# Attention on 8 cores: the value product with the probabilities stationary, accumulated by query

**Profiler page.** One profiled execution on the slowest core, in us unless ns is written; L12 is line 12 of the kernel. 1 busy time (PEld: TensorE's weight loads), 2 busy tenths in 40 slices (PEclk: granted clock), 3 DMA queues, 4 the chain that ended last, 5 costly groups with the idle time before them and its releaser, 6 DMA issues. The chain is left out here.

```text
span 2723.4 us, 46366 instructions; the slowest of 8 cores (2708.9 to 2723.4 us)
## 1 busy us (share of the span) xinstructions
PE 2393.8 (88%) x13416; PEld 1096.4 (40%) x13416; DVE 1196.5 (44%) x2651; ACT 1742.5 (64%) x2572; POOL 530.3 (19%) x441
## 2 busy tenths in 40 slices
PE   2588888887956899999999999999988779999999
PEld 1254444444422334344443444444333335444444
DVE  4444555554754413131331322333334446776676
ACT  0465666665435799999999999899888614111111
POOL 0112444342022000324232132130000011121110
PEclk8698888888978899999999999999999889999999
DMA  8999999993622101121201111110004053122203
GB/s 229 207 203 198 212 210 210 196 213 94 169 73 53 30 1 28 49 49 47 52 26 45 36 34 40 38 52 3 20 20 119 8 155 88 47 71 54 58 5 124
DMA packets 284421, 242.91 MB, mean 89 GB/s; under 512 B 208546, under 2 KB 241842, under 8 KB 283860
## 3 DMA queue, kind: packets, MB, share of 16 engines
q1 hardware_dynamic: 264660, 195.63, 30.0%
q0 software_dynamic: 19520, 44.31, 7.1%
HBM read 189.34 MB, written 25.45 MB: 79 GB/s over the span
## 5 line engine op out<-in xcount | busy, mean ns | idle before, releaser
L1915 ACT ACTIVATE PT<-bk 128x1024 bf16<-128x1024 f32 x1168 | 1138.7, 1024 | 157.9 <-PE bk L1769 97.7
L1769 PE MATMUL bk<-MQ,KTx 128*128 128x512 bf16 x2176 | 656.2, 382 | 24.8 <-DVE MQ L2066 15.6
L1788 PE MATMUL bk<-PT,Vreg 128*128 128x512 bf16 x2176 | 643.6, 379 | 11.0 <-DVE osb L2001 9.6
L588 PE MATMUL bk<-Wkv,xT 128*128 128x512 bf16 (+1 forms) x1024 | 239.4, 386 | 98.1 <-DMA xT<-xn 81.4
L1788 PEld LDWEIGHTS bk<-PT,Vreg 128*128 128x128 bf16 x2176 | 208.3, 97 | 283.1 <-issue 43.5
L2291 ACT ACTIVATE rst<-bk 128x512 f32<-128x512 f32 x128 | 76.5, 597 | 349.7 <-PE bk L2240 319.8
L1769 PEld LDWEIGHTS bk<-MQ,KTx 128*128 128x128 bf16 x2176 | 165.4, 98 | 254.4 <-issue 202.5
L2017 DVE TENSOR_SCALAR rsc<-bk 128x1 f32<-128x1 f32 x128 | 20.0, 156 | 498.7 <-PE bk L1811 487.6
L2255 PE MATMUL bk<-W2b,hid 128*128 128x512 bf16 x1024 | 222.3, 379 | 0.0
L698 ACT ACTIVATE xjunk<-Woutb 128x1024 bf16<-128x1024 f32 x128 | 135.5, 1059 | 104.6 <-DMA Woutb<-xr 90.2
L2369 DVE TENSOR_TENSOR KTx<-bk,KTx 128x512 f32<-128x512 f32 x256 | 175.8, 691 | 40.4 <-DVE KTx L2369 31.3
(11 more groups left out here) (242 smaller groups left out, 2860.7 us busy)
## 6 DMA issues: line engine op xcount, KB each, us to landing
Woutb<-xr SPq DMA_DIRECT2D x128, 512.0 KB, 5.4
wld<-w_ada POOLq DMA_DIRECT2D x64, 256.0 KB, 3.1
Vreg<-w_ff SPq DMA_DIRECT2D x32, 512.0 KB, 3.3
KTx<-xr SPq DMA_DIRECT2D x16, 512.0 KB, 5.6
out<-KTx SPq DMA_DIRECT2D x16, 512.0 KB, 2.7
KTx<-w_ada SPq DMA_DIRECT2D x2, 2048.0 KB, 22.0
xt_scr<-xT SPq DMA_DIRECT2D x16, 256.0 KB, 5.7
KTx<-w_in POOLq DMA_DIRECT2D x16, 256.0 KB, 6.8
```

Of the source, the lines that this page charges most:

```text
L588: e.matmul(o, lhsT=xT[q % 2][:, k, c0:c0 + 128], rhs=m.Wkv[:, k, 256:256 + n], start=(k == 0), stop=False)
L1769: mm = e.matmul(o, lhsT=lk, rhs=MQ[p][g][:, s_ // 16, :], start=True, stop=(mk is None))
L1788: mm = e.matmul(OB[g], lhsT=lv, rhs=PT[n % NPT][:, g * 512:(g + 1) * 512], start=(idx == 0), stop=(idx == nb - 1))
L1915: e.activation(out=PT[n % NPT][:], in_=SC[n % 2][:], func=AF.Exp).then_inc(a_e, 1)
```

**Old kernel.**

| what | value |
|---|---|
| median of 3 runs | 2725.92 us |
| span of the profiled execution, slowest core | 2723.4 us |
| TensorE matmul busy | 2393.8 us, 88% |
| ScalarE busy | 1742.5 us, 64% |
| VectorE busy | 1196.5 us, 44% |
| the exponentials of the units (L1915) | 1138.7 us busy, x1168, mean 1024 ns |
| the score matmuls (L1769) | 656.2 us busy, x2176 |
| the value matmuls (L1788) | 643.6 us busy, x2176 |
| granted TensorE clock of the slowest core, mean | 0.941 |

**Computes.**

```python
s_s = jnp.where(ok_s[:, :, None], s_s, NEG_INF)
p_s = jax.nn.softmax(s_s.reshape(B, N_KV, GQA_GROUP, Q_BLOCK, n_top * SEL_BLOCK), axis=-1)
o_s = jnp.einsum('bgrtnl,bgtnld->btgrd', p_s.astype(v_g.dtype), v_g)
...
p_w = jax.nn.softmax(s_w, axis=-1)
o_w = jnp.einsum('bgrtk,bkgd->btgrd', p_w.astype(v_w.dtype), v_w)
return gblk[..., 0:1] * o_c + gblk[..., 1:2] * o_s + gblk[..., 2:3] * o_w
```

**Change tried.** The probabilities of one head (128 keys x 128 queries) become the stationary operand and the 65 value columns the moving one: eight matmuls of 65 columns for a unit, into query-major accumulators of 260 columns for each g. A first matmul with a row of zeros opens each accumulator. The copy to `osb` and the step `outT` are gone; VectorE's `combine` reads the accumulators out of PSUM for 8 heads at once, and the next branch's values wait for it (`v_osb`). The planner's cost of values goes from 0.432 to 0.245, and the last tile's steps are ordered anew.

```diff
@@ def pe_values(e, k, u)
             if w == 0:
                 o = (s_ * 2 + g) * 66
-                lv = Vflat[:, o:o + 128]
+                rv = Vflat[:, o:o + 65]
             else:
-                o = idx * 132 + g * 66
-                lv = vwb[p][:].rearrange("p a d -> p (a d)")[:, o:o + 128]
-            mm = e.matmul(OB[g], lhsT=lv, rhs=PT[n % NPT][:, g * 512:(g + 1) * 512], start=(idx == 0), stop=(idx == nb - 1))
+                rv = vwb[p][:, idx, g * 66:g * 66 + 65]
+            if idx == 0:
+                e.matmul(OB[g][:, 0:260], lhsT=zrow[:, 0:128], rhs=zrow[:, :], start=True, stop=False)
+            for r in range(4):
+                h = 4 * g + r
+                mm = e.matmul(OB[g][:, r * 65:(r + 1) * 65], lhsT=PT[n % NPT][:, h * 128:(h + 1) * 128], rhs=rv,
+                              start=False, stop=(idx == nb - 1 and r == 3))
         mm.then_inc(p_o, 1)
@@ def dve(e)
-        def copy_out(k, w):
-
-            b = 2 * k + w
-            last = U0[k] + (len(SEL[k]) if w == 0 else NU[k])
-            e.wait_ge(p_o, last)
-            if k >= 1:
-                e.wait_ge(p_f, FI["outT", k - 1, w] + 1)
+        def combine(k, w):
+
+            p, b = k % 2, 2 * k + w
+            e.wait_ge(p_o, U0[k] + (len(SEL[k]) if w == 0 else NU[k]))
+            ov = m.pairs[2][:].rearrange("p (g c) -> p g c", g=2)[:, :, 0:260].rearrange("p g (r d) -> p g r d", d=65)
+            gv = gates[p][:, :].rearrange("p (g r b) -> p g r b", g=2, b=3)[:, :, :, 1 + w]
...
+            own(e.tensor_scalar(out=r8(0), in0=ov[:, :, :, 64], scalar1=1e-30, scalar2=None, op0=ALU.max))
+            after_own()
+            own(e.reciprocal(out=rsb[:, 8:16], in_=rsb[:, 0:8]))
+            after_own()
+            own(e.tensor_tensor(out=r8(16), in0=r8(8), in1=gv, op=ALU.mult))
+            after_own()
+            if b > 0:
+                e.wait_ge(v_at, b)
             for g in range(2):
-                e.tensor_copy(out=osb[w][g][0:65, :], in_=OB[g][0:65, :]).then_inc(v_osb, 1)
+                e.tensor_tensor(out=otmp[:, 4 * g:4 * g + 4, :], in0=ov[:, g, :, 0:64],
+                                in1=rsb[:, 16 + 4 * g:20 + 4 * g].unsqueeze(2).broadcast_to([128, 4, 64]), op=ALU.mult).then_inc(v_osb, 1)
+            e.wait_ge(v_osb, 2 * (b + 1))
+            e.tensor_tensor(out=attn[p][:], in0=attn[p][:], in1=otmp[:], op=ALU.add).then_inc(v_at, 1)
@@ def plan(), the steps beside a tile's units
-                steps = [("outT", k - 1, 0), ("outT", k - 1, 1), ("mixT", k - 1, 0)] if k >= 1 else list(LATER)
+                steps = [("mixT", k - 1, 0)] if k >= 1 else list(LATER)
```

More of the change, by code:

```diff
@@ L1446, in stage_attn @@
     rsc = sb("rsc", [128, 16], F32, st)
-    rsb = sb("rsb", [128, 16], F32, st)
-    osb = [[sb("osb%d_%d" % (w, g), [65, 512], F32, st) for g in range(2)] for w in range(2)]
-    otmp = sb("otmp", [128, 4, 64], F32, st)
+    rsb = sb("rsb", [128, 24], F32, st)
+    otmp = sb("otmp", [128, 8, 64], F32, st)
+    zrow = sb("zrow", [1, 260], BF16, st)
     Vflat = m.Vsel[:].rearrange("p a g d -> p (a g d)")
@@ L1500, in pieces @@
             return [0.15] * 4 if 2 <= n < 6 else [0.45] * 2
-        return {"outT": [0.14] * 8, "mixT": [0.2] * 4}[what]
+        return {"mixT": [0.2] * 4}[what]
     def head_pairs(k):
@@ L1512, in vector_time @@
             return 0.3 + 1.0 * len(mask_blocks(k, n))
-        return {"head": 1.5, "topk": 3.2, "outT": 3.6, "mixT": 0.9, "mod": 0.9}[what]
+        return {"head": 1.5, "topk": 3.2, "mixT": 0.9, "mod": 0.9}[what]
     def unit(k, u):
@@ L1525, in stage_attn @@
     UA, UB, UC, AHEAD, LATE, FAR = 0, 0.86, 0.6, 0.3, 0.15, 1.5
+    VALUES = 0.245
     def plan():
@@ L1544, in step_ready @@
                 r = max(r, rel["topk", k, 1])
-            if what == "outT":
-                r = max(r, osb_end[k, n])
             if what == "mixT":
-                r = max(r, rel["outT", k, 1])
+                r = max(r, rel["comb", k, 1])
             return r
@@ L1589, in plan @@
                     s, j, c, _ = side[0]
-                    if s[0] == "outT" and (s[1], 1) not in osb_end:
+                    if s[0] == "mixT" and ("comb", s[1], 1) not in rel:
                         p_ready = 1e9
@@ L1610, in plan @@
                     choice = "P"
-                elif v_ready <= pe and pe + 0.432 <= latest:
+                elif v_ready <= pe and pe + VALUES <= latest:
                     choice = "V"
@@ L1614, in plan @@
                     choice = "P"
-                elif v_ready <= p_ready and max(pe, v_ready) + 0.432 <= latest:
+                elif v_ready <= p_ready and max(pe, v_ready) + VALUES <= latest:
                     choice = "V"
@@ L1618, in plan @@
                     choice = "P"
-                elif max(pe, v_ready) + 0.432 <= latest:
+                elif max(pe, v_ready) + VALUES <= latest:
                     choice = "V"
@@ L1623, in plan @@
                 if choice == "V":
-                    pe = max(pe, v_ready) + 0.432
+                    pe = max(pe, v_ready) + VALUES
                     slot[m].append(("values", nv))
@@ L1627, in plan @@
                         w = 1 if vu == NU[vk] - 1 else 0
-                        dve = max(dve, pe + 0.25) + 1.5
+                        dve = max(dve, pe + 0.25) + 1.6
                         osb_end[vk, w] = dve
                         vec.append(("out", vk, w))
+                        dve += 0.6
+                        rel["comb", vk, w] = dve
                     nv += 1
@@ L1657, in plan @@
         return slot, before, vec
-    LAST = [("outT", NOWN - 1, 0), ("outT", NOWN - 1, 1), ("mixT", NOWN - 1, 0)]
-    USES = {"chunk": (0, 1), "outT": (0, 1), "mixT": (0,)}
+    LAST = [("mixT", NOWN - 1, 0)]
+    USES = {"chunk": (0, 1), "mixT": (0,)}
     def uses(s):
@@ L1677, in sp_load_a @@
         if k == 1:
-            e.wait_ge(g_z, 5)
+            e.wait_ge(g_z, 6)
         if k >= 2:
@@ L1705, in sp_gates @@
         if k >= 2:
-            e.wait_ge(f_rel, FI["outT", k - 2, 1] + 1)
+            e.wait_ge(v_at, 2 * (k - 1))
         e.dma_start(out=gates[p][:], in_=m.g_scr[i, :, :]).then_inc(d_lb[p], 16)
@@ L1819, in pe_mask @@
         return e.matmul(bank(n)[:, (ka % 4) * 128:(ka % 4 + 1) * 128], lhsT=mb[:, ka, :], rhs=identb[:], start=True, stop=True)
[L1821 to L1825, removed]
     def pe_mixT(e, k, j):
         if j == 0:
-            e.wait_ge(f_rel, FI["outT", k, 1] + 1)
-            e.wait_ge(v_at, 4 * (k + 1))
+            e.wait_ge(v_at, 2 * (k + 1))
         return e.transpose(out=bank(0)[:, j * 128:(j + 1) * 128],
@@ L1852, in pe_piece @@
             mm = pe_mask(e, k, n, j)
-        if what == "outT":
-            mm = pe_outT(e, k, n, j)
         if what == "mixT":
@@ L1880, in pe @@
         e.wait_ge(d_tab, 160)
+        e.wait_ge(g_z, 1)
         for s in FIRST:
@@ L1891, in pe @@
         e.wait_ge(g_wo, 16)
[L1892 to L1897, removed]
+        for i in range(2):
+            e.wait_ge(m.ff_tile[i], tile_landed(i))
+            for hf in range(2):
+                project(e, m, i, hf)
+            if i == 0:
+                for s in LAST:
+                    pe_step(e, s)
     def act_chunk(e, step):
@@ L1956, in pool @@
     def pool(e):
+        e.memset(zrow[:], 0.0).then_inc(g_z, 1)
         for g in range(2):
@@ L1991, in after_own, with r8 @@
                 e.wait_ge(v_c, done[0])
-        def copy_out(k, w):
-            b = 2 * k + w
-            last = U0[k] + (len(SEL[k]) if w == 0 else NU[k])
-            e.wait_ge(p_o, last)
-            if k >= 1:
-                e.wait_ge(p_f, FI["outT", k - 1, w] + 1)
+        def combine(k, w):
[3 more added lines that the diff above has]
+            gv = gates[p][:, :].rearrange("p (g r b) -> p g r b", g=2, b=3)[:, :, :, 1 + w]
+            def r8(o):
+                return rsb[:, o:o + 8].rearrange("p (g r) -> p g r", g=2)
+            own(e.tensor_scalar(out=r8(0), in0=ov[:, :, :, 64], scalar1=1e-30, scalar2=None, op0=ALU.max))
[6 more added lines that the diff above has]
+                e.wait_ge(v_at, b)
             for g in range(2):
-                e.tensor_copy(out=osb[w][g][0:65, :], in_=OB[g][0:65, :]).then_inc(v_osb, 1)
+                e.tensor_tensor(out=otmp[:, 4 * g:4 * g + 4, :], in0=ov[:, g, :, 0:64],
+                                in1=rsb[:, 16 + 4 * g:20 + 4 * g].unsqueeze(2).broadcast_to([128, 4, 64]), op=ALU.mult).then_inc(v_osb, 1)
+            e.wait_ge(v_osb, 2 * (b + 1))
+            e.tensor_tensor(out=attn[p][:], in0=attn[p][:], in1=otmp[:], op=ALU.add).then_inc(v_at, 1)
         def step(s):
@@ L2067, in step @@
                 ins.then_inc(f_rel, 1)
[L2068 to L2092, removed]
             if what == "mixT":
@@ L2111, in dve @@
             if s[0] == "out":
-                copy_out(s[1], s[2])
+                combine(s[1], s[2])
             else:
```

**Forecast.** The prediction took ScalarE, not TensorE, as the bound over most of the attention stage. Gains of 3, 9 and 28 us of ScalarE's idle time and 5 at the stage's end made 45 us: 2681 us, range 2656 to 2706.

**After the run.** Run time went up by 1.8%.

The change made the kernel slower: median 2773.43 us against 2725.62 us for the kernel before in the same set of runs, a ratio of 1.0176 (95% interval 1.0156 to 1.0196), 48 us more. Ratios leave out runs in which one half of the chip ran disturbed; medians of all runs include them.

What follows compares the result with a forecast made beforehand.

Steps and rivals of the forecast that it cites:

- The loop over the two score banks: Attention stage, long tiles: two exponentials take 1.93 us in a loop without values matmul, so time saved on TensorE buys nothing.
- Eight matmuls of 65 columns take 0.25 us: A unit's values on TensorE: 0.25 us instead of 0.43, freeing 0.18 us in each of 1168 units, 210 us.
- The strongest way to slower: Just-written probabilities load in 80 ns, not 31: a unit takes 1.07 us of TensorE, end near 2880 us; slower overall 0.09.
- It pays only where ScalarE waits for TensorE: ScalarE's idle of 29 us before 1100, 25 until 1700, 72 after: 3, 9 and 28 us back, 5 at stage's end.
- The term of 28 us: After 1700 us, where tiles are short and side work overfills the slots: 28 of 72 us of ScalarE idle back.
- the term of 9 us: From 1100 to 1700 us: 9 of 25 us of idle before ScalarE's exponentials come back.
- The term of 5 us: At the attention stage's end: 5 us back without the two transposed steps.

**Why the prediction was wrong.**

It forecast 2681 us, 45 us faster; the kernel took 2773, 48 us slower.

The main cause of the measured outcome is the order of the value matmuls, which the change altered through the planner's cost. With 0.245 in place of 0.432 the planner queues the values of 952 units one score unit behind their own (60 before). TensorE then waits for the exponential that is still running, does its values, and only then the scores of the unit after next, so 0.22 us enter the loop over the two score banks: 2.15 us for two exponentials instead of 1.93. With the same instructions and the values held to two units behind, the kernel took 2699.97 us, 0.988 of the kernel before; with the kernel before and only the planner's cost altered it took 1.043 of its time. The order alone turns 33 us of gain into 48 us of loss. With the instructions of the change and only the cost of 0.432 put back, the kernel was faster too, at 0.9945 of the kernel before.

- **The loop over the two score banks holds no values matmul, so TensorE's time buys nothing there.** This was the reading that mattered, and the first half of it was true of the trace before (1.93 us for two exponentials). The step that failed was to carry it over to the kernel after, where the values stand in the loop and make it 2.15 us. The diff showed the new cost in the planner and the test `max(pe, v_ready) + VALUES <= latest`; with 0.432 the values of the unit just finished missed that limit, with 0.245 they pass it. That limit lies 0.62 us before the running exponential ends. The exponential before it ended, in the planner's numbers, 0.915 us before that end, so values of 0.432 are done 0.48 us ahead and values of 0.245 are done 0.67 us ahead. From an exponential's end to the start of the one on the refilled bank the planner thus reckons 0.05 + 0.245 + 0.59 = 0.885 us, less than the 0.965 that it gives the exponential running meanwhile. In the trace the same way takes 0.15 + 0.23 + 0.59 + 0.16 = 1.13 us, while the exponential running meanwhile needs 0.92: the hand-overs of 0.15 and 0.16 us are not in the limit, and the difference is the 0.21 us for which ScalarE stands idle in each pair. The prediction costed the instructions and took the order for given.
- **Eight matmuls of 65 columns take 0.25 us.** Right: eight take 0.40 us with the latency of one (0.19), 30 ns apart, and the scores start 0.23 us after them. Value matmuls on the selected units went from 643.6 to 437.9 us busy. The transposes and the copies went as well.
- **The strongest way to slower: freshly written weights load in 80 ns each.** The wrong danger: each weight load and its matmul took 30 ns, as the 31 ns of the halo matmuls promised. The real danger was in the planner, and no sentence priced it.
- **It pays only where ScalarE waits for TensorE: 3 us back before 1100 us, 9 until 1700, 28 after, and 5 at the end.** In the kernel as changed nothing came back before the exponentials: their idle time was 43, 55 and 81 us in the three stretches, where it was 29, 25 and 72. With the values held two units behind it is 43, 21 and 37 us: 4 us back in the middle, and 35 late, of which the idle time before the exponentials of the compressed scores, 18.5 us where it was 3.7, takes 15 again. In the middle the count says more than the idle time: 608 exponentials in 600 us (568 of units, 40 of compressed scores) where there were 599 (557 and 42), so about 9 us of work, as exponentials in a run without a gap stand 0.954 us apart and not 0.967. So TensorE's time did buy a little even in the unbroken loop. (The early stretch is not like for like, as that kernel's stage began 14 us later.) From the first to the last exponential that kernel needed 1340 us against 1378, 38 us less, and its ratio says 33: below the 45 forecast. The term of 28 us was too large (about 20), and the term of 9 us came out about right, by luck: less than half of it was the idle time that it was taken from. The term of 5 us fits: from the last exponential of a unit to the end of the kernel it was 548 us before, 539 in the kernel as changed and 544 with the values two behind, though no run tells whether the missing transposes did it. The early and late waits of TensorE for the next tile's loads (35.9 us in that kernel, up to 8.6 us each) are new, since side steps come up earlier; planning those steps 8 us later in the kernel as changed cut such waits from 28.8 to 4.9 us and brought about 13 us at most. What they cost with the values two behind was not run.

With the cost of 0.432 back, most values stand three units behind, and the median, 2715.39 us, was 15 us above the one with values two behind; its trace has 30.0 us of waits for VectorE's combine at the branch ends against 6.8, but nothing was run that isolates it.

**What to carry to other kernels.**

When an engine's order comes from a planner, a changed cost is a change of order; count where things land before pricing the instructions, and run the new form in the old order as the first experiment. In a queue served in order, work that depends on the newest result must stand behind the work that feeds the bottleneck, even if it is short: 0.23 us of values ahead of the scores cost 81 us, more than twice the 33 us that the change gained with the values two behind. Between two double-buffered engines, write out the loop with its hand-overs: a planner's slack must hold them, not only the busy times.

**What the runs showed of the hardware.**

- 128x128 bf16 weights that ScalarE had just written, each used for 65 columns, follow each other every 30 ns at the full granted clock (eight in 0.40 us, latency 0.19 us), as those of the halo matmuls did (31 ns for 64 columns).
- The 0.97 us between exponentials before was not ScalarE's own rate. When scores are ready early, as for the second of each pair in the kernel after, two exponentials of 1.02 us take 1.94 us together, 0.92 us apart. So some 0.05 us per unit lay in the loop over the two banks, not in the engine. With the cheaper values two units behind, a run without a gap stood 0.954 us apart.
